# Stacking u over four phase pairs by DMA in the SSM half of a hybrid encoder layer, with stacked state and convolution tables and the output bias on GpSimd

## The edit

The projection of u writes its PSUM bank in order of phase (its moving operand is read with a stride of 8 tokens), and u is kept by phase pair. For each strip, 16 DMAs from SBUF to SBUF stack four phase pairs of a 32-channel group on the 128 partitions (Vp for strips 0 to 3, Vo for the others). State and history matmuls read 128 rows, two per product in place of eight; the causal convolution reads the same stack with tables Kst, four column tiles of 32 at a time. History is done in 16 pieces of two strips each in place of 8 of four strips, and the first of them are issued inside the projection of strip 3. The bias of the first LayerNorm is added to the residual on GpSimd in place of the ninth matmul of `mix`. GpSimd now expands Cmod and normalizes strip 3 (ScalarE did both), VectorE expands Bm (GpSimd did). The memory for descriptors of software DMAs is set to 8192. The diff, cut to its core:

```diff
-    nc = bass.Bass("TRN2", target_bir_lowering=False)
+    nc = bass.Bass("TRN2", target_bir_lowering=False, dynamic_dma_scratch_size=8192)
...
-        Wst = front_only.enter_context(nc.sbuf_tensor("Wst", [128, 4, 8, 2, 128], BF16))
+        Wst = front_only.enter_context(nc.sbuf_tensor("Wst", [128, 16, 2, 2, 128], BF16))
...
+        Vo = sb("Vo", [128, 4, 4, 2 * NC], BF16)
...
-            uprev = tb("uprev", [128, 4, NMAIN], BF16)
+            Vp = tb("Vp", [128, NPREV, 4, 4, 2 * NC], BF16)
...
-        u2 = [sb("u%d" % i, [128, 4, 512], BF16) for i in range(2)]
+        u2 = [sb("u%d" % i, [128, 4, 4, 2 * NC], BF16) for i in range(2)]
...
-                return (u2[s % 2][:, g[1], 0:W] if is_out(s) else uprev[:, g[1], s * 512:(s + 1) * 512]), bank[:, 0:W]
+                return ((u2[s % 2][:] if is_out(s) else ust)[:, :, g[1], 0:W // 4],
+                        bank[:, 0:W].rearrange("p (q n) -> p q n", q=4))
...
+        def stacked(s):
+            return Vo[:] if is_out(s) else Vp[:, s]
+
+        def by_phase(ap):
+            return ap.rearrange("p (n r) -> p r n", r=T)
...
+                def stack_u(s):
+
+                    wait_acc_free(sp, ("proj", s, 3))
+                    if s > NPREV:
+                        sp.wait_ge(acc_mm, ACC_AT[("ssm", s - 1, 3)] + 1)
+                    src = u2[s % 2][:] if is_out(s) else ust
+                    for jj in range(4):
+                        for q in range(4):
+                            sp.dma_start(out=stacked(s)[(3 - q) * 32:(4 - q) * 32, jj],
+                                         in_=src[jj * 32:(jj + 1) * 32, q]).then_inc(v_in, 16)
...
+                stack_u(2)
                 for t in range(20, 24):
                     load_x(t)
+                stack_u(3)
+                sp.wait_ge(v_in, 256 * NPREV)
+                sp.dma_start(out=ustB0[:], in_=dr["gbc"][1]).then_inc(p_b0, 16)
+                stack_u(4)
...
                     load_xr(s)
+                    if s + 1 < NSTRIP:
+                        stack_u(s + 1)
...
                             if g[0] == "u":
                                 c0 = 768 + g[1] * 128
-                                ins = pe.matmul(bank[:, 0:W], lhsT=w_inb[:, kt, c0:c0 + 128], rhs=tT[:, kt, 0:W],
+                                ins = pe.matmul(bank[:, 0:W].rearrange("p (r n) -> p r n", r=T),
+                                                lhsT=w_inb[:, kt, c0:c0 + 128], rhs=by_phase(tT[:, kt, 0:W]),
...
+                def conv_tables():
+                    pe.wait_ge(g_cm, 2)
+                    pe.wait_ge(d_bm, 4)
+                    pe.wait_ge(g_b0, 1)
+                    for g in range(8):
+                        bank = take_acc(("kmm", g))
+                        pe.matmul(bank[:], lhsT=zer[:], rhs=Cmod[0:64, 0, :, 0, :], start=True, stop=False,
+                                  skip_group_check=True)
+                        for k in range(2):
+                            j = 2 * g + k
                             for comp in range(2):
-                                c0 = (k * 2 + comp) * 128
-                                ins = pe.transpose(out=bank[:, c0:c0 + 128],
-                                                   in_=Xb[:, ct, k0 + k, comp].rearrange("p a b c -> p (a b c)"),
-                                                   identity=identb[:])
-                        ins.then_inc(tp_mm, 1)
-
-                def conv_tables():
-                    pe.wait_ge(a_cm, 2)
-                    pe.wait_ge(g_bm, 4)
-                    for ct in range(4):
-                        bank = take_acc(("kmm", ct))
-                        for jj in range(4):
-                            for comp in range(2):
-                                ins = pe.matmul(bank[jj * 32:(jj + 1) * 32, 0:256].rearrange("p (l c) -> p l c", c=32),
-                                                lhsT=Bm[:, 4 * ct + jj, comp, :], rhs=Cmod[:, 0:8, 4 * ct + jj, comp, :],
-                                                start=comp == 0, stop=comp == 1, tile_position=(0, jj * 32))
+                                for b in range(4):
+                                    ins = pe.matmul(
+                                        bank[b * 32:(b + 1) * 32, k * 256 + (6 - 2 * b) * 32:(k + 1) * 256].rearrange(
+                                            "p (l c) -> p l c", c=32),
+                                        lhsT=Bm[:, j, comp, :], rhs=Cmod[:, 0:2 + 2 * b, j, comp, :], start=False,
+                                        stop=comp == 1, tile_position=(0, b * 32), skip_group_check=True)
...
-                        for n in range(4):
-                            wait_acc_free(pe, ("proj", s, n))
+                        pe.wait_ge(v_in, 256 * (s + 1))
...
                         for comp in range(2):
                             col = (ct * 2 + comp) * NC
-                            for r in range(T):
-                                for jj in range(4):
-                                    ins = pe.matmul(BIG[:, jj, col:col + nch],
-                                                    lhsT=Wst[jj * 32:(jj + 1) * 32, ct, T - 1 - r, comp, :],
-                                                    rhs=uc[jj * 32:(jj + 1) * 32, :, r], start=r == 0, stop=r == T - 1,
-                                                    tile_position=(jj * 32, 0), skip_group_check=True)
+                            for jj in range(4):
+                                for h in range(2):
+                                    ins = pe.matmul(BIG[:, jj, col:col + nch], lhsT=Wst[:, 4 * ct + jj, comp, 1 - h, :],
+                                                    rhs=stacked(s)[:, jj, ct, h * nch:(h + 1) * nch], start=h == 0, stop=h == 1,
+                                                    skip_group_check=True)
                         if ct == 3:
                             ins.then_inc(s_mm, 1)
 
                 def history(h):
 
-                    ct, pair = h // 2, h % 2
+                    ph, ct, pair = h // 8, h // 2 % 4, h % 2
                     if h == 0:
                         pe.wait_ge(tp_ev, TP_AT[("wst", 7)] + 1)
-                        for n in range(4):
-                            wait_acc_free(pe, ("proj", NPREV - 1, n))
+                    if h % 8 == 0:
+                        pe.wait_ge(v_in, 256 * (2 * ph + 2))
                     if h >= 2:
                         pe.wait_ge(hh_fr, h - 1)
-                    uc = chunks(uprev[:, ct, :])
                     for comp in range(2):
-                        col = comp * NPREV * NC
-                        for r in range(T):
-                            for jj in (2 * pair, 2 * pair + 1):
-                                ins = pe.matmul(BIG[:, jj, col:col + NPREV * NC],
-                                                lhsT=Wst[jj * 32:(jj + 1) * 32, ct, T - 1 - r, comp, :],
-                                                rhs=uc[jj * 32:(jj + 1) * 32, :, r], start=r == 0, stop=r == T - 1,
-                                                tile_position=(jj * 32, 0), skip_group_check=True)
+                        for jj in (2 * pair, 2 * pair + 1):
+                            for b in range(2):
+                                ins = pe.matmul(
+                                    BIG[:, jj, comp * 2 * NC:(comp + 1) * 2 * NC].rearrange("p (q n) -> p q n", q=2),
+                                    lhsT=Wst[:, 4 * ct + jj, comp, 1 - b, :], rhs=Vp[:, 2 * ph:2 * ph + 2, jj, ct, b * NC:(b + 1) * NC],
+                                    start=b == 0, stop=b == 1, skip_group_check=True)
                     ins.then_inc(hh_mm, 1)
...
-                        yv = chunks(bank[:, 0:W])
-                        uc = chunks(u2[s % 2][:, ct, 0:W])
-                        for l in range(1, T):
-                            pe.matmul(yv[:, :, l:T], lhsT=Kblk[:, ct, l, :], rhs=uc[:, :, 0:T - l], start=l == 1,
-                                      stop=False, skip_group_check=True)
+                        uv = stacked(s)
+                        for d in range(T):
+                            hs = 2 if d < T - 1 else 1
+                            for jj in range(4):
+                                pe.matmul(bank[jj * 32:(jj + 1) * 32, d * nch:(d + hs) * nch],
+                                          lhsT=Kst[:, 4 * ct + jj, d, :], rhs=uv[:, jj, ct, 0:hs * nch],
+                                          start=d == 0, stop=False,
+                                          tile_position=(0, jj * 32), skip_group_check=True)
                         if ct == 0 and s < SAMP:
                             pe.wait_ge(h_half, s - NPREV + 1)
                         if ct == (2 if s < SAMP else 0):
...
                         for r in range(T):
                             for comp in range(2):
                                 for jj in range(4):
-                                    j = 4 * ct + jj
```

(166 more changed lines are left out.)

56 lines of the change are left out of this document (14 added, 42 removed).

## The computation

```python
# u: the 512 wide SSM input, 32 groups of 16 channels; one 64 wide complex state per group
bu_re = jnp.einsum('blgc,gpc->blgp', ug, bb_re)
bu_im = jnp.einsum('blgc,gpc->blgp', ug, bb_im)
_, _, hr, hi = lax.associative_scan(combine, (a_re, a_im, bu_re, bu_im), axis=1)
y = (jnp.einsum('blgp,gcp->blgc', hr, c_re) - jnp.einsum('blgp,gcp->blgc', hi, c_im))
y = y.reshape(Bn, L, SSM_WIDTH) + d_skip * u
y = jax.nn.gelu(y, approximate=False)
y = y * jax.nn.sigmoid(y @ w_glu + b_glu)
...
proj = x @ w_in                                   # x is LayerNorm_in(x), with gain and bias
q, k, v, u = jnp.split(proj, [PROJ_Q, PROJ_Q + PROJ_KV, PROJ_Q + 2 * PROJ_KV], axis=-1)
mix = jnp.concatenate([a, s], axis=-1) @ w_out    # a: windowed attention, s: the SSM's y
h = layer_norm(DN_ALPHA * x + mix, ln1_g, ln1_b)
g, up = jnp.split(h @ w_gate_up, 2, axis=-1)
f = (jax.nn.silu(g) * up) @ w_down
y = layer_norm(DN_ALPHA * h + f, ln2_g, ln2_b)
```

## The kernel as it stood

| what | before |
|---|---|
| time, median of 3 runs | 1146.97 us (1146.8 to 1155.53) |
| the profiled execution's own time | 1149.99 us |
| its span, slowest of 8 cores | 1148.2 us (1136.4 to 1148.2) |
| TensorE matmul busy | 973.5 us (85%), 7940 instructions |
| VectorE / ScalarE / GpSimd busy | 525.3 / 382.2 / 300.2 us |
| TensorE busy in 100:150, 150:200, 200:250 us | 30.8, 47.8, 34.8 us; granted clock 0.62, 0.60, 0.65 |
| TensorE busy in 300:350, 350:400, 400:450, 450:500 us | 44.8, 41.7, 45.6, 45.0 us; granted clock 0.93, 0.93, 0.93, 0.90 |
| TensorE busy in 600:1148 us (feed-forward) | 526.6 of 548 us, granted clock 0.98 |

### One profiled run, no edit

How to read it: one execution, slowest core, us unless ns; L and a number is a source line. 1 busy time by engine, 2 the same in 40 slices (tenths; PEclk the granted TensorE clock), 3 DMA queues, 4 the chain that set the end, 5 groups by cost and what they waited for, 6 DMA issues and landing times. The chain is left out here.

```text
span 1148.2 us, 21064 instructions; the slowest of 8 cores (1136.4 to 1148.2 us)
## 1 busy us (share of the span) xinstructions
PE 973.5 (85%) x7940; PEld 523.7 (46%) x7940; DVE 525.3 (46%) x923; ACT 382.2 (33%) x570; POOL 300.2 (26%) x270
## 2 busy tenths in 40 slices
PE   1664799678898898877756999999999999999996
PEld 1242222244354454454442656544656544656543
DVE  7991334535566566573622223255213255213255
ACT  6485212134543654635423123121213121213120
POOL 1693200112504205104020010443010443011343
PEclk9877565768988989978868999999999999999999
DMA  9830320267326142330572999511976521966121
GB/s 241 191 95 3 92 37 1 36 130 131 74 80 143 40 136 72 111 85 1 164 154 65 242 244 219 93 74 57 211 142 106 92 74 57 201 99 104 20 74 74
DMA packets 45618, 122.36 MB, mean 107 GB/s; under 512 B 7056, under 2 KB 18576, under 8 KB 45520
## 3 DMA queue, kind: packets, MB, share of 16 engines
q0 software_dynamic: 16592, 45.91, 25.6%
q1 hardware_dynamic: 28928, 75.10, 20.5%
HBM read 142.84 MB, written 30.10 MB: 151 GB/s over the span
## 5 line engine op out<-in xcount | busy, mean ns | idle before, releaser
L1876 PE MATMUL BIG<-d_hT,d_wgu 128*128 128x256 bf16 (+1 forms) x1376 | 232.9, 328 | 6.5 <-DVE d_actT L1979 6.5
L1876 PEld LDWEIGHTS BIG<-d_hT,d_wgu 128*128 128x128 bf16 x1376 | 135.4, 98 | 97.0 <-issue 7.5
L1888 PE MATMUL d_down<-d_wdn,d_actT 128*128 128x512 bf16 x792 | 171.4, 379 | 0.0
L1979 DVE TENSOR_TENSOR d_actT<-BIG,d_sgq 128x512 bf16<-128x512 f32 (+1 forms) x88 | 49.0, 558 | 168.5 <-PE BIG L1876 156.4
L1888 PEld LDWEIGHTS d_down<-d_wdn,d_actT 128*128 128x128 bf16 x792 | 77.5, 98 | 92.8
L1876 PE MATMUL ACC<-d_hT,d_wgu 128*128 128x256 bf16 (+1 forms) x688 | 118.0, 325 | 0.5 <-DVE d_actT L1979 0.5
L534 PE MATMUL TP<-identb,xb 128*128 128x128 bf16 x416 | 40.3, 259 | 80.1 <-ACT xb L892 34.6
L2004 POOL DMA_DIRECT2D d_wgu<-w_gate_up x62 | 33.0, 533 | 255.1 <-PE BIG L1876 172.3
L1907 ACT ACTIVATE d_sgq<-BIG 128x512 bf16<-128x512 f32 (+1 forms) x88 | 43.0, 490 | 168.4 <-PE BIG L1876 160.7
L552 PE MATMUL ACC<-tT,w_inb 128*128 128x512 bf16 (+1 forms) x288 | 79.9, 436 | 21.8 <-ACT tT L921 7.7
L1876 PEld LDWEIGHTS ACC<-d_hT,d_wgu 128*128 128x128 bf16 x688 | 67.3, 98 | 44.8 <-issue 1.0
(11 more groups left out here) (213 smaller groups left out, 1372.4 us busy)
## 6 DMA issues: line engine op xcount, KB each, us to landing
d_wgu<-w_gate_up POOLq DMA_DIRECT2D x66, 512.0 KB, 7.4
z_sc<-xr SPq DMA_DIRECT2D x18, 512.0 KB, 5.1
d_r1q<-z_sc SPq DMA_DIRECT2D x18, 512.0 KB, 13.0
xt<-xprev SPq DMA_DIRECT2D x16, 512.0 KB, 9.1
xt<-xmain SPq DMA_DIRECT2D x16, 512.0 KB, 6.6
xr<-xmain SPq DMA_DIRECT2D x16, 512.0 KB, 12.6
y_main<-d_yo SPq DMA_DIRECT2D x16, 512.0 KB, 2.6
wdn_bf<-w_down POOLq DMA_DIRECT2D x11, 512.0 KB, 10.2
```

Source lines behind the costliest of these rows:

```text
L1876: ins = pe.matmul(gu_bank(u, g)[:, 0:cn], lhsT=wgu[b][:, kt, g * 128:(g + 1) * 128], rhs=hT[p % 2][:, kt, c0:c0 + cn], start=kt == 0, stop ...
L1888: ins = pe.matmul(dnb[h][:], lhsT=actT[:, j, n * 128:(n + 1) * 128], rhs=wdn[:, j, h * 512:(h + 1) * 512], start=j == 0, stop=j == NJ - 1)
L1979: dv.tensor_tensor(out=actT[:, j, c0:c0 + cn], in0=gu_bank(u, 1)[:, 0:cn], in1=sgq[u % 2][:, 0:cn], op=ALU.mult).then_inc(am, 1)
```

## Measured

Slower: a run takes 7.4% more time than it did.

| what | before | after |
|---|---|---|
| time, median of all four runs | 1151.25 us (1146.8 to 1252.25) | 1234.64 us (1232.12 to 1237.73) |
| ratio to before | | 1.0739, 95% interval 1.0674 to 1.0805 |
| span of the profiled execution | 1148.2 us | 1232.8 us |
| TensorE busy | 973.5 us | 1053.6 us |
| first state matmul of strip 4 | 235.8 us | 272.7 us |

The account below looks back on a forecast made before the run. TensorE was taken to set the pace in the front part, feed-forward unchanged: 1147 less 39 us (history and strip 4's wait, net of losses) less 31 us (steady strips) gives 1077 us, 8 times in 10 between 1045 and 1125 us.

Parts of the forecast that it names:

- all the gains forecast together: Whole kernel: net 39 us from the front part up to strip 4, plus 31 us from the steady strips.
- the strongest way to a slower kernel: Front part: Cmod's products at Bm's rate hold GpSimd from about 100 to 225 us; kernel ends at 1165 us.
- history's 231 ns for 256 columns: History: rate of the 256 old matmuls (59.1 us), applied to the 128 new matmuls of 128 columns.
- The prediction gave slack to both: Steady strips: GpSimd's bias addition and VectorE's strided store were said to have slack.
- History: Front part: TensorE's history matmuls fall from 59.1 to 14.8 us, 44 us less.
- VectorE's share of history: Front part: 19.9 + 18.3 us plus overhead of smaller pieces, some 45 us, nearly hidden beside TensorE from strip 3's projection on.
- States of the prompt strips: Steady strips: 1024 matmuls become 256 of the same 64 columns, 31.3 us becomes 8 us.
- TensorE's wait for GpSimd's normalization of strip 4: Front part: TensorE idled 32.2 us; 15 us come back as bias rows and Bm's mask products leave GpSimd.
- Cmod's products on GpSimd: Ahead of strip 4's projection: 9 times Bm's elements; with waits for stacking DMAs, a loss of 20 us together.
- the waits forecast for the shared u buffer: Strips 0 to 3 share one u buffer: waits for 16 DMAs per strip, within 20 us together with Cmod's products.
- 84 to 91% busy in its four slices: Steady strips: TensorE was read as busy 84 to 91% in the table's slices.
- where 31 us were forecast: Steady strips: 70% of 44 us from states, bias matmuls and convolution, less the last strip's added 4 us.

## Afterwards

### Why the prediction was wrong

**The main cause.** The change made the u projection read its moving operand with a stride of 16 bytes. That raised its 288 matmuls from 79.9 to 249.5 us of TensorE, a mean of 277 to 866 ns each. The kernel before with this read alone took 1318.6 us in place of 1148.4 us (+170 us); the changed kernel with a contiguous read took 1095.7 us in place of 1234.6 us (-139 us). Everything else in the change gained 84 us beside the strided read (1318.6 - 1234.6), and 170 less 84 is the loss of 86 us against that 1148.4 us.

**The step that failed: a term left out.** The sum of the prediction priced what was removed (history, states, bias matmuls) and what was added on GpSimd, VectorE and the DMA queues, but gave the u projection no term, since its matmuls and columns stay the same. Its access pattern did not. The term is +170 us, more than all the gains forecast together (70 us). It was also missing from the other side: the strongest way to a slower kernel was taken to be GpSimd's products for Cmod, at 123 us.

**Why the rates before hid it.** The sum took history's 231 ns for 256 columns as a plain rate to be scaled by columns. Those matmuls already read with a stride of 16 bytes, and so did the states' at 31 ns for 64 columns: 0.48 ns a column, no more than the 0.58 ns of the contiguous u projection (75.8 us for 256 matmuls of 512 columns). They were slow, but they use 32 rows of the array each and overlap, two at a time in history and four in the states. The run that only stored u in phase order, so that the same matmuls read contiguously, took history from 59.1 to 22.0 us and the states from 35.5 to 15.6 us. With 128 rows nothing overlaps, and the price is plain: 900 ns from one matmul's start to the next, 1.76 ns a column. Half of that is 0.88 ns and a quarter 0.44 ns; history had 0.90 and the states 0.48 ns. The Trainium skill says on the page "TensorEngine Tiling (Array Packing)", in "Key Properties", that different tiles can load weights and multiply in parallel; history with contiguous reads agrees, at 0.34 ns a column (22.0 us for 256 matmuls of 256 columns), under one cycle of 2.4 GHz.

**What kind of limit it is.** In the changed kernel a matmul of the u projection started every 900 ns both at a granted clock of 1.00 (79 to 97 us) and at 0.50 (204 to 225 us), while before one started every 216 ns at 1.00 and every 427 ns at 0.50. So the operand's read paces them and not the array's clock. A stride of 4 bytes in place of 16 brought them to 83.5 us, against 79.6 us for the contiguous read. The Trainium skill's page "SBUF — State Buffer", in "Door 1: The DMA port swizzle (why `[64,N]` ≈ `[32,N]`)", states lines of 16 bytes and that at least two accesses must fall in a line for full bandwidth. By that rule four accesses a line at 4 bytes are free and one a line at 16 bytes is not, and the two runs agree. The same section of the Trainium skill also names 8 bf16 elements as how far a stride is still free; there the two differ, and the measurement decides: at 8 elements this read costs 4.2 times at the high clock. No run has a stride between 4 and 16 bytes.

**The second miss: VectorE's strided store and GpSimd's additions have no slack.** The prediction gave slack to both. VectorE's 20 products into catT went from 8.6 to 56.8 us (0.44 to 3.1 us each), and the output projection's matmuls wait for the last of them. Both parts of the change are in this number. With the u projection's read made contiguous, the products took 58.3 us and TensorE waited 31.3 us for catT; with the store made contiguous as well, they took 19.8 us and the wait was 4.1 us, and the time fell from 1095.7 to 1072.0 us. So the stride of the store is worth 38.5 us of VectorE. The other 11 us above the 8.6 us of before come from GpSimd: in the kernel with both contiguous, a product of 0.41 us took up to 2.56 us where it met a GpSimd instruction on the residual, and ended 0.28 us after it. GpSimd has 18 more of these since it adds the bias. What they cost the kernel in time was not measured alone. In the change as made, TensorE's waits for catT were 11.3 us.

**The other terms.**
- History: 59.1 us was to become 14.8 us and became 13.1 us (10.6 us with the contiguous reads). The reason was only half the right one: with the kernel before's own matmuls, a contiguous read alone gives 22.0 us.
- VectorE's share of history, forecast at 45 us and nearly hidden, measured 42.2 us (22.7 + 19.5). It was hidden: TensorE waited 0.9 us for it in its history matmuls (4.8 us with both accesses contiguous). The 82.7 us that VectorE waited for TensorE there, while the slow projection ran between the pieces, are not a cost of their own.
- States of the prompt strips: 31.3 us was to become 8 us and became 10.1 us.
- TensorE's wait for GpSimd's normalization of strip 4 was to lose 15 of 32.2 us and lost 10 (22.1 us).
- Cmod's products on GpSimd took 2.2 us each, not the 31 us that Bm's rate would give: the feared way to 1165 us did not happen. Bm's four took 0.49 to 5.24 us for the same shape, so their mean of 3.4 us was no rate per element.
- The stacking DMAs took 1.8 us each from issue to landing. Of the waits forecast for the shared u buffer, the kernel with both accesses contiguous shows 15.1 us in which ScalarE waited for it to be free, and 6.1 us in which TensorE waited for ScalarE behind that.
- The prediction read TensorE as 84 to 91% busy in its four slices; the lowest is 83% (41.7 of 50 us). Nothing hangs on it.
- The sum without the strided read and the strided store is close, in part by luck. With both accesses contiguous the kernel took 1072.0 us against the 1077 us forecast, but the split was off and its errors cancelled: strip 4's states start 60 us earlier than before (175.4 against 235.8 us) where 39 us were forecast, and the strips from there to the feed-forward part take 16 us less (378.6 against 394.3 us) where 31 us were forecast. In these strips TensorE lost more work than was forecast, as the convolution with its last matmul fell from 33.3 (25.0 + 8.3) to some 16 us, and the waits took back more than half of it; which wait is worth how much was not taken apart.

### What to carry to other kernels

When a change keeps the count and size of matmuls but alters how an operand is read or written, price the access pattern as a term of its own: a bf16 moving operand read at 16 bytes a column cost 4.2 times here at the high clock and 2.1 times at the low one, one at 4 bytes 1.05 times. Do such a permutation where an engine already moves the data at its own pace: ScalarE read PSUM in phase order in the same 541 ns, while the same permutation as a VectorE store into SBUF cost some six times (2.5 to 2.7 us against 0.43 us with GpSimd idle). When work moves to GpSimd, ask what VectorE does at that time: a contiguous product of 0.41 us ended only after the GpSimd instruction that it met. And before taking a rate from a row, ask whether its instructions overlap: storing u in phase order, one small edit to the kernel before, was worth 45 us by itself (1102.7 us), nearly all that the whole change gave with its u read mended (1095.7 us), though less than with its store mended too (1072.0 us).

### What the runs showed of the hardware that was not expected

- A 128-row bf16 matmul of 512 columns with a moving operand at a stride of 16 bytes: one every 900 ns, the same at granted clocks of 1.00 and 0.50. Contiguous: one every 216 ns at 1.00 and every 427 ns at 0.50. At 4 bytes: 83.5 us for the 288 matmuls, against 79.6 us contiguous.
- 32-row matmuls hide that price by overlap: 31 ns for 64 strided columns over four row tiles, and contiguous ones go to 12 ns (12.7 us / 1024).
- A VectorE bf16 product of 128x512 that reads contiguously and writes with a stride of 16 bytes: 2.5 to 2.7 us with GpSimd idle, up to 4.5 us beside GpSimd's instructions, against 0.43 us contiguous with GpSimd idle.
- A contiguous VectorE bf16 product can wait out a GpSimd instruction: on each of the 8 cores of the kernel with both accesses contiguous, 9 or 10 of the 20 products took over 0.6 us, and every one of these ended 0.27 to 0.29 us after a GpSimd instruction.
- ScalarE's GELU that reads 32-bit values at a stride of 64 elements and writes contiguously: 1.0 us against 0.58 us.
